# First weight groups in parts, splits moved at the layer seams, a reordered routing chain

### What is the reference?

```python
h = concatenate([meta, x])
for layer in range(2):
    xn = rmsnorm(h, norm_mix_g[layer])
    q, k, v, u = split(xn @ w_in[layer])         # 8 query heads, 2 key/value heads of 64; 512 pooling channels
    a = chunk_window_attention(q, k, v, attn_sinks[layer])
    p = multiscale_pool(u, pool_w[layer], pool_scale[layer])
    h = h + concatenate([a, p]) @ w_out[layer]
    xn = rmsnorm(h, norm_ffn_g[layer])
    if layer == 0:
        f = (silu(xn @ w_gate) * (xn @ w_up)) @ w_down           # 1024 -> 3584 -> 1024
    else:
        top_vals, top_idx = top_k(xn @ w_router, 2)               # of 8 experts
        gates = softmax(top_vals)
        f = sum_e gate_e * swiglu(xn, w_gate[e], w_up[e], w_down[e])
    h = h + f
return rmsnorm(h[16:], final_norm_g)
```

### What does the change do?

- The input and weight group 0 are loaded in four parts each, in turns; group 1 in two halves. ScalarE and VectorE split them part by part. Group 0's products go by input tile with both column halves inside, and wait per quarter.
- Fewer fillers: four instead of seven at the start, waiting for the constants alone; those around the routing are gone.
- The turn of v comes after group 2; layer 0's square sum after group 1. Splits of groups 2, 3, 4 and 5, and of the dense block's second group, move in ScalarE's and VectorE's order. Tables are loaded by small warming activations.
- Routing: the places come from two products instead of three, the totals from two more behind them on another bank; `posa` is gone (slot numbers start at 1000 instead). The gathered halves are scaled and split as each comes, ahead of the gates. GpSimd's copy of h_tok waits for the gathered split.

```diff
-            for b in range(2):
-                sp.dma_start(h_t[:, 4 * b:4 * b + 4, :], x_t[:, 4 * b:4 * b + 4, :]).then_inc(x_loaded[b], 16)
-            load(0, w_mix[0, 0])
-            load(1, w_mix[0, 1])
+            for q in range(4):
+                part = slice(PART * q, PART * (q + 1))
+                sp.dma_start(h_t[:, 2 * q:2 * q + 2, :], x_t[:, 2 * q:2 * q + 2, :]).then_inc(x_loaded[q], 16)
+                sp.dma_start(raw[:, 0, part], w_mix[0, 0, :, part]).then_inc(
+                    early_loaded[q] if q < 3 else loaded[0], 16)
+            sp.dma_start(raw[:, 1, 0:GW // 2], w_mix[0, 1, :, 0:GW // 2]).then_inc(early_loaded[3], 16)
+            sp.dma_start(raw[:, 1, GW // 2:], w_mix[0, 1, :, GW // 2:]).then_inc(loaded[1], 16)
...
             pool.wait_ge(x_tok_ready, 2 * NT)
+            pool.wait_ge(xg_lo_ready, 2)
             pool.tensor_copy(h_tok[:], x_tok[:]).then_inc(h_tok_ready, 1)
...
-                square_sum(2 * l)
+                if l:
+                    square_sum(2 * l)
...
-                    if gg == 0:
-                        pe.wait_ge(proj_evicted, 6 * l + 2)
-                        for i, (c0, c1) in enumerate(KEY_BLOCKS):
-                            mm = pe.transpose(bank[0:c1 - c0, FILL[2], i * P:(i + 1) * P], v_t[:, c0:c1], ident[:])
-                        mm.then_inc(v_turned, 1)
+                    if l == 0 and gg == 0:
+                        square_sum(0)
+                pe.wait_ge(proj_evicted, 6 * l + 2)
+                for i, (c0, c1) in enumerate(KEY_BLOCKS):
+                    mm = pe.transpose(bank[0:c1 - c0, FILL[2], i * P:(i + 1) * P], v_t[:, c0:c1], ident[:])
+                mm.then_inc(v_turned, 1)
...
             pe.wait_ge(consts_built, CONSTS)
-            pe.wait_ge(xn_lo_ready, 4)
-            keep_clock(7, 7)
+            keep_clock(7, 4)
...
-            keep_clock(HEAD_OUT, 2)
             pe.wait_ge(tok_square_sum, KT - 1)
...
             pe.wait_ge(route_step, CHOSEN)
-            pe.matmul(bank[:, 4, 0:8], before[:], chosen[:, 0, :], start=True, stop=True)
-            pe.matmul(bank[:, 4, 8:16], before[:], chosen[:, 1, :], start=True, stop=False)
-            pe.matmul(bank[:, 4, 8:16], ones[:], chosen[:, 0, :], start=False, stop=True)
-            pe.matmul(bank[:, 4, 16:24], ones[:], chosen[:, 0, :], start=True, stop=False)
-            pe.matmul(bank[:, 4, 16:24], ones[:], chosen[:, 1, :], start=False,
-                      stop=True).then_inc(places_psum, 1)
-            keep_clock(3, 3)
+            pe.matmul(bank[:, 4, 0:16], before[:], chosen[:].rearrange("p t e -> p (t e)"), start=True, stop=True)
+            pe.matmul(bank[:, 4, 8:16], ones[:], chosen[:, 0, :], start=False, stop=True,
+                      skip_group_check=True).then_inc(places_psum, 1)
+            for t in range(NT):
+                m = pe.matmul(bank[:, 3, 0:8], ones[:], chosen[:, t, :], start=t == 0, stop=t == NT - 1)
+            m.then_inc(totals_psum, 1)
...
             gather(0)
-            keep_clock(3, 3)
...
+            gained(0, 1)
+            gathered_rest(0, 0)
+            gained(1, 2)
+            gathered_rest(0, 1)
+            split(MOE + 2)
             dve.wait_ge(gap_exp_ready, NT)
...
-            gained(0, 1)
             dve.wait_ge(route_step, GATED)
             gates_of(0)
             end = dve.value_load(rounds[0:1, 0:1], min_val=EXPERTS, max_val=2 * EXPERTS)
-            gathered_rest(0, 0)
-            gathered_rest(0, 1)
-            split(MOE + 2)
```

More of the change, by code:

```diff
@@ L59 @@
 OUT_BANK = (3, 4, 5, 6, 0, 1, 2, 7)
-GAP, CHOSEN, ROUTED = 5, 11, 17
-GATED = 24
+GAP, CHOSEN, PLACED, ROUTED = 5, 11, 12, 16
+GATED = 23
+PART = GW // 4
 AHEAD = 2
@@ L82, in build @@
         meta_sink = sb("meta_sink", [HD, 4])
-        warm = sb("warm", [P, 5])
+        warm = sb("warm", [P, 8])
         pw = sb("pw", [P, 2 * POOL_GROUPS, P])
@@ L163, in build @@
             y_lo = r("y_lo", [P, 2, 512], F32R)
-            lg, top, oh1, oh2, ga, gb, chosen, posa = (
+            lg, top, oh1, oh2, ga, gb, chosen = (
                 r(n, [P, NT, EXPERTS]) for n in
-                ("lg", "top", "oh1", "oh2", "ga", "gb", "chosen", "posa"))
+                ("lg", "top", "oh1", "oh2", "ga", "gb", "chosen"))
             top_at = r("top_at", [P, NT, EXPERTS], U32)
@@ L174, in build @@
             rounds = r("rounds", [P, 1], I32)
-        x_loaded = [sem("x_loaded0"), sem("x_loaded1")]
+        x_loaded = [sem(f"x_loaded{q}") for q in range(4)]
+        early_loaded = [sem(f"early_loaded{q}") for q in range(4)]
+        early_hi_ready = sem("early_hi_ready")
+        early_lo_ready = sem("early_lo_ready")
         consts_loaded = sem("consts_loaded")
@@ L243, in build @@
         places_psum = sem("places_psum")
+        totals_psum = sem("totals_psum")
         pick_ready = sem("pick_ready")
@@ L388, in _ @@
             pool.memset(mask[:], 0.0).then_inc(consts_built, 1)
-            pool.iota(slot_no[:], [[1, P]], base=0, channel_multiplier=0,
+            pool.iota(slot_no[:], [[1, P]], base=1000, channel_multiplier=0,
                       allow_small_or_imprecise_dtypes=True).then_inc(consts_built, 1)
@@ L408, in _ @@
             pool.wait_ge(consts_built, CONSTS)
-            pool.affine_select(band0[:], band0[:], [[0, POOL_GROUPS], [1, BAND]], ALU.is_ge, 0.0, base=0,
-                               channel_multiplier=-1).then_inc(bands_built, 1)
             for g in range(POOL_GROUPS):
@@ L416, in _ @@
                                    ALU.min).then_inc(bands_built, 1)
+            pool.affine_select(band0[:], band0[:], [[0, POOL_GROUPS], [1, BAND]], ALU.is_ge, 0.0, base=0,
+                               channel_multiplier=-1).then_inc(bands_built, 1)
             pool.wait_ge(bands_built, 5)
@@ L486, in project @@
                 g0 = MIX1 * l
[L487 to L492, removed]
+                if l == 0:
+                    whi, wlo = (w[:, 0, :].rearrange("p (k m) -> p k m", k=KT) for w in (w_hi, w_lo))
+                else:
+                    whi, wlo = weights(g0, "p (k m) -> p k m", k=KT)
+                for k in range(KT):
+                    pe.wait_ge(xn_lo_ready, KT * 2 * l + k + 1)
+                    if l == 0 and k < 6:
+                        pe.wait_ge(early_lo_ready, k // 2 + 1)
+                    elif l == 0:
+                        wait_rest(pe, 0)
+                    for c in range(2):
+                        cols = slice(c * P, (c + 1) * P)
                         m = split_product(bank[:, c, 0:L], whi[:, k, cols], wlo[:, k, cols],
                                           xn_hi[:, k, :], xn_lo[:, k, :], k == 0, k == KT - 1)
-                    m.then_inc(proj_part if c == 0 else weights_done, 1)
-                square_sum(2 * l)
+                        if k == KT - 1:
+                            m.then_inc(proj_part if c == 0 else weights_done, 1)
+                if l:
+                    square_sum(2 * l)
                 qc = out_cols(l)
                 for gg in range(2):
-                    whi, wlo = weights(g0 + 1 + gg, "p (c k m) -> p c k m", c=2, k=KT)
+                    g = g0 + 1 + gg
+                    whi, wlo = (w[:, g % SPLIT, :].rearrange("p (c k m) -> p c k m", c=2, k=KT) for w in (w_hi, w_lo))
                     for c in range(2):
+                        if g == 1 and c == 0:
+                            pe.wait_ge(early_lo_ready, 4)
+                        else:
+                            wait_rest(pe, g)
                         for k in range(KT):
@@ L734, in _ @@
             logits(5)
+            logits(6)
             turn_hidden_state(4)
-            turn_hidden_state(5)
-            logits(6)
-            turn_hidden_state(6)
             logits(7).then_inc(logits_psum, 1)
-            turn_hidden_state(7)
-            keep_clock(HEAD_OUT, 2)
+            for k in range(5, KT):
+                turn_hidden_state(k)
             pe.wait_ge(tok_square_sum, KT - 1)
@@ L890, in project @@
                 g0 = MIX1 * l
+                split(g0 + AHEAD)
                 rms_of(2 * l)
-                for g in range(3):
-                    split(g0 + g + AHEAD)
+                split(g0 + 3)
+                split(g0 + 4)
                 act.wait_ge(v_turned, l + 1)
@@ L898, in project @@
                 act.activation(v_tok[:, 2, :], bank[:, FILL[2], 2 * P:3 * P], ACT.Copy).then_inc(v_evicted, 1)
-                split(g0 + 5)
+                act.activation(warm[:, 5 + l:6 + l], eps[:], ACT.Exp)
             def warm_sqrt(n):
@@ L972, in attention @@
                         pool_high(l, 3)
-                    if s == 2:
+                    if s == 1:
+                        split(MIX1 * l + 5)
+                    elif s == 3:
                         split(MIX1 * l + 6)
@@ L978, in attention @@
                         split(MIX1 * l + 8)
+            act.wait_ge(consts_built, CONSTS)
+            warm_sqrt(2)
             act.wait_ge(gain_loaded, 16)
```

(84 more changed lines are left out.)

### What does the profiler show before the change?

How to read it: one execution, slowest core, us unless ns; L and a number is a source line. 1 busy time by engine, 2 the same in 40 slices (tenths; PEclk the granted TensorE clock), 3 DMA queues, 4 the chain that set the end, 5 groups by cost and what they waited for, 6 DMA issues and landing times.

```text
span 1487.9 us, 21726 instructions
## 1 busy us (share of the span) xinstructions
PE 1451.0 (98%) x8058; PEld 1249.0 (84%) x8058; DVE 1164.5 (78%) x1009; ACT 939.9 (63%) x810; POOL 20.0 (1%) x43
## 2 busy tenths in 40 slices
PE   6999999999999999999999999999999999999997
PEld 6899999999898887888788788878878878887885
DVE  5576666666665888888898898898898889888886
ACT  4454333334545767767776776777677677677775
POOL 3000000000001000000000000000000000000000
PEclk9999999999999999999999999999999999999999
DMA  9234544544414989999898998989889898988991
GB/s 360 96 114 157 183 170 170 175 176 160 142 58 162 358 332 355 348 339 364 339 361 329 346 356 334 371 329 375 331 328 370 337 344 347 359 345 339 362 373 75
DMA packets 58588, 419.16 MB, mean 282 GB/s; under 512 B 7088, under 2 KB 7088, under 8 KB 7856
## 3 DMA queue, kind: packets, MB, share of 16 engines
q1 hardware_dynamic: 58544, 418.54, 74.2%
HBM read 417.46 MB, written 1.05 MB: 281 GB/s over the span
## 4 chain that ended last, share of the span: by engine, by line
PE 89%; DVE 3%; ACT 3%; issue 3%; DMA 0%; DVEq 0%; ACTq 0%; SPq 0%
PE bank L451 27%; PE bank L453 26%; PE bank L452 26%; ACT w_hi L873 2%; PE bank L769 2%; PE bank L821 2%; DVE w_lo L1154 1%; PE bank L616 1%; DVE xg_lo L1471 1%; PE bank L599 1%; PE bank L588 1%; PE bank L537 0%; DMA raw<-w_mix 0%; PE bank L779 0%; PE bank L780 0%
## 5 line engine op out<-in xcount | busy, mean ns | idle before, releaser
L1154 DVE TENSOR_TENSOR w_lo<-raw,w_hi 128x2048 fp32r<-128x2048 f32 x396 | 900.0, 2289 | 229.1 <-ACT w_hi L873 228.4
L873 ACT ACTIVATE w_hi<-raw 128x2048 fp32r<-128x2048 f32 x396 | 755.7, 1915 | 198.8 <-PE bank L453 197.7
L451 PE MATMUL bank<-w_hi,xg_hi 128*128 128x512 f32 x896 | 354.8, 396 | 3.2 <-DVE w_lo L1154 2.8
L453 PE MATMUL bank<-w_hi,xg_lo 128*128 128x512 f32 x896 | 349.7, 390 | 0.0
L452 PE MATMUL bank<-w_lo,xg_hi 128*128 128x512 f32 x896 | 349.1, 390 | 0.0
L451 PEld LDWEIGHTS bank<-w_hi,xg_hi 128*128 128x128 f32 x896 | 168.4, 188 | 39.7 <-issue 5.8
L453 PEld LDWEIGHTS bank<-w_hi,xg_lo 128*128 128x128 f32 x896 | 168.2, 188 | 35.7
L452 PEld LDWEIGHTS bank<-w_lo,xg_hi 128*128 128x128 f32 x896 | 168.4, 188 | 33.4
L451 PE MATMUL bank<-w_hi,ht_hi 128*128 128x512 f32 x448 | 179.7, 401 | 2.2 <-DVE w_lo L1154 2.2
L451 PE MATMUL bank<-xn_hi,w_hi 128*128 128x272 f32 (+1 forms) x608 | 179.8, 296 | 1.6 <-DVE h_t L1290 1.1
L453 PE MATMUL bank<-w_hi,ht_lo 128*128 128x512 f32 x448 | 177.6, 397 | 0.0
(11 more groups left out here) (189 smaller groups left out, 1263.7 us busy)
## 6 DMA issues: line engine op xcount, KB each, us to landing
raw<-w_moe SPq DMA_DIRECT2D x336, 1024.0 KB, 5.2
raw<-w_ffn SPq DMA_DIRECT2D x42, 1024.0 KB, 4.8
raw<-w_mix SPq DMA_DIRECT2D x18, 1024.0 KB, 6.8
h_t<-x_t SPq DMA_DIRECT2D x2, 544.0 KB, 4.6
out<-n_tok SPq DMA_DIRECT2D x2, 512.0 KB, 2.7
pw<-pool_w SPq DMA_DIRECT2D x1, 512.0 KB, 13.1
g_final<-final_g SPq DMA_DIRECT2D x1, 512.0 KB, 14.5
router<-w_router SPq DMA_DIRECT2D x1, 32.0 KB, 13.6
```

The costliest lines, as they stand in the source:

```text
L451: pe.matmul(o, a_hi, b_hi, start=start, stop=False)
L453: return pe.matmul(o, a_lo, b_hi, start=False, stop=stop)
L873: act.activation(w_hi[:, g % SPLIT, :], raw[:, g % RAW, :], ACT.Copy).then_inc(hi_ready, 1)
L1154: dve.tensor_tensor(w_lo[:, g % SPLIT, :], raw[:, g % RAW, :], w_hi[:, g % SPLIT, :].bitcast(F32), ALU.subtract).then_inc(lo_ready, 1)
```

### How long did it take before?

| quantity | before |
|---|---|
| median of three runs | 1488.68 us (1488.1 to 1489.47) |
| profiled execution, its time and its span | 1489.91 us, 1487.9 us |
| TensorE busy, of the span | 1451.0 us (98%) |
| VectorE and ScalarE busy | 1164.5 us and 939.9 us |
| TensorE busy from 530 to 1480 us (950 us) | 944.08 us |
| TensorE's waits in the first 130 us | 9.5 us for xn_lo (before the fillers), 2.6 us for v_t, 1.5 us for neg_max, 1.1 us for h_t, 0.8 us for the squares |
| granted clock, 31.7 to 38.0 us | 0.73 |
| granted clock, 451.5 to 459.6 us and 459.6 to 466.8 us | 0.71 and 0.85 |

### What was expected?

The prediction took TensorE, busy for 98% of the span, as the bound. Start and layer 0 11.5, layer 1 2.5, dense seam 0.5 and routing 5 us sum to 19.5 us less: 1469.2 us, range 1464.5 to 1475.

### What happened to the run time?

Faster: a run takes 1.0% less time than it did.

The changed kernel takes 1473.38 us (median of four runs, 1471.61 to 1474.1); the kernel before, measured again beside it, took 1488.39 us. The ratio is 0.9896, with an interval of 0.9883 to 0.9908: 15.0 us less. Both profiles lie at an end of their kernel's runs: after's four runs have spans from 1469.9 to 1472.4 us, and further runs of before had 1485.3 to 1487.7 us against the 1487.9 us of its profile. So the traces show some 3 us more than the medians, and differences between single traces are read with that in mind.

A forecast was written before the change was run, and what follows sets the result against it.

The forecast's parts named there:

- The experts: Expert part, nearly two thirds of the span: left as they are, with no gain counted.
- 7 for the seams: Layer seams: 4 us more in layer 0, 2.5 us in layer 1, 0.5 us for the seam to the dense block.
- The first product at 7.6 us instead of 15.14: Kernel start: with input and first weight group split in quarters, the first product runs 7.5 us earlier.
- just matches: Start, group 0: a feed of 1.5 us per quarter keeps up with twelve products at 0.126 us each.
- 4 us more in layer 0 from the turn of v, the maxima and the square sum: Layer 0: waits of 2.6, 1.5 and 0.8 us fall away, minus a later split; 11.5 us with the start.
- 3 us for the dense block's seam and layer 1: Layer 1's turn and maxima waits, 1.7 and 1.2 us, counted as 2.5 us; 0.5 us for the dense block's seam.
- 5 us for the routing: Routing before the experts: 1.6 us at "chosen", 3 us from products and filler, 1.5 us at the rest, minus 1 us.
- 4.6 were forecast: Routing up to the gather: 1.6 us from "chosen", 3 us from three fewer placing products and the filler holding the gather back.
- the first half's rest: Between gather and experts: it no longer waits for the gathered second half, worth 1.5 us.
- The copy of h_tok on GpSimd, moved later, gives 1 us back at the third expert split: Routing: the later copy collides with the third expert split and costs 1 us of the gain.
- The way to the slower side: a low clock without the fillers, to 1492 us: Start and first expert groups: low TensorE clock plus late small transfers eat the gain, ending at 1492 us; chance of slower 0.01.

### Why the time fell inside the range, and which term of the forecast failed

The measured 15.0 us come mainly from the reordered layer seams, next from the early start, and hardly from the routing. Each part alone on the old kernel: the seams 10.3 us (1477.82 us), the start in quarters 5.3 us (1482.83 us), the routing chain 1.3 us (1486.71 us). They add up to 16.9 us, near the 15.0 us of all together; the intervals, 1.3 to 2.5 us to either side, do not show an interaction. The experts, which the forecast left out as nearly two thirds of the span, take 69% of it (1021.1 of 1487.9 us in the old kernel's trace, with what follows them); no term hangs on that. Forecast were 19.5 us, to 1469.2 us; 1473.38 us lies inside the stated range of 1464.5 to 1475 us. That is in part luck, since the terms' errors offset each other: 7.5 us were forecast for the early start, 7 for the seams and 5 for the routing, and alone they were worth 5.3, 10.3 and 1.3 us.

- **The first product at 7.6 us instead of 15.14.** It came at 7.73 us, and the quarters fed TensorE without gaps in that trace. In three other runs with the same quarters TensorE waited 0.4, 1.5 and 2.0 us for the last quarter of group 0, so the feed that "just matches" has no margin. And the full 7.5 us are not what the start is worth alone. With the start alone TensorE waited those 2.0 us and then 2.7 us for the square sum, and 5.3 us were left.
- **4 us more in layer 0 from the turn of v, the maxima and the square sum.** The mechanism was right. In the old kernel TensorE stood 2.6 us for v_t because VectorE's chain (squares, split, reciprocal, v) ended after group 1; with the turn behind group 2 the same chain is hidden: v was ready at 31.62 us before and at 31.58 us with the seams alone, where TensorE no longer waited for it. The seams alone removed every one of these waits in layer 0. The old profile shows that such a wait can be charged twice, since the products behind the two waits ran at granted clocks of 0.50 and 0.59. Together, layer 0 was 13.6 us shorter in the traces than before (58.8 against 72.4 us to its output); the forecast had 11.5 us. Part of that is the old profile itself: with the routing chain alone changed and the old start kept, a trace reached the same point at 70.3 us, 11.5 us behind the changed kernel, which is the size that was forecast for the start and layer 0 together.
- **3 us for the dense block's seam and layer 1.** From layer 0's output to layer 1's it took 373.6 instead of 376.9 us, 3.3 us less, and the same 373.6 us with the seams alone on the old kernel; with the start alone it was 376.2 us.
- **5 us for the routing.** This is the step that failed: 1.3 us were measured. Its first half held. "chosen" fell from 1.80 to 0.18 us once GpSimd's copy was out of the way, and the gather began 5.2 instead of 10.7 us after the last output product, 5.5 us less where 4.6 were forecast. Its second half did not. The forecast said that the first expert product would follow the first half's rest (the low part of the gathered tokens' first half), worth 1.5 us. It did not read which credits that product waits for; a credit is a semaphore that an engine raises by an instruction of its own in its queue. ScalarE gives one only behind the gate exponentials and their table load of 1.28 us, which the change had moved behind the gathered halves. TensorE stood 3.7 us where it had stood 0.35 us in the old kernel, behind 1.5 us of fillers, and the next products ran at 1.2 GHz. Of the 5.5 us, 2.8 went between the gather's start and the experts (9.6 against 6.8 us): about 0.9 in the gather itself, whose first 3.7 us had a granted clock of 0.54, and 1.9 in the longer gap behind it. Another 1.6 went behind (1022.7 against 1021.1 us).
- **Is that credit the whole cause?** No. With the routing chain alone changed on the old kernel and ScalarE's and VectorE's credits given early, the first expert product came 3.7 us sooner than without, but the kernel took 1486.03 us against 1486.71: TensorE then waited 2.5 us for the fourth expert group's split, and lost clock again. The wait moved. What ends last is VectorE's order, in which the gates stand ahead of that split. Their exponentials, at 461.86 us, were in time: VectorE finished its third expert split only at 462.92 us. From there the first operation of the gates, 0.17 us of work on 2 columns in the old kernel, took 1.88 us beside GpSimd's copy; the other gates ended at 465.83 us, and VectorE's load of the round count left it idle for 1.12 us more before the fourth split. What moving the copy or that load would give was not tried. In the whole changed kernel, ScalarE's credit alone given early cut its wait from 3.7 to 1.0 us; a wait of 1.3 us for VectorE's credit behind the gates came instead, and the 1471.21 us are not clear of 1473.38 us.
- **The copy of h_tok on GpSimd, moved later, gives 1 us back at the third expert split.** It collided elsewhere. That split took its usual 2.28 us while GpSimd's copy stretched to 3.82 us; the gates' first operation behind it was the one held, 1.85 us.
- **The way to the slower side: a low clock without the fillers, to 1492 us.** The clock did fall around the routing, to 0.50, but it cost microseconds and not the gain. With eight pairs of fillers in the gap the first expert products ran at 0.23 us each and the rest of the kernel took 1.6 us less in the trace (1021.1 against 1022.7 us); the median, 1470.13 us, is not clear of the changed kernel's 1473.38 us by the intervals.

The Trainium skill, in "SBUF — State Buffer", section "Who interferes with whom", says that VectorE and GpSimd share one pair of ports as an exclusive lock, that a VectorE instruction with two SBUF inputs contends there with a GpSimd instruction that reads SBUF, and that in VectorE's 2-port modes the one that issues first has the pair for its whole instruction while the other blocks fully. The trace agrees with such a lock. The third expert split, which has two SBUF inputs, ends at 447.79 us, the copy, begun at 445.73 us in the record, ends at 449.55 us, some 1.8 us later and near the 1.89 us that it took in the old kernel, and the gates' first operation ends at 449.56 us.

### What carries over to other kernels?

At a seam, list what stands in each engine's queue ahead of the operation that another engine waits for: moving a dependent step (here the turn of v) one group later hid a chain that itself stayed as long, and the reordered seams together were worth about twice the start (10.3 against 5.3 us). When a chain is reordered, follow the credits too, the semaphores that are raised behind unrelated work; and when one is freed, look for the next operation in the same queue before counting the gain. Price an early start by the next wait behind it, not by the first product.

### What did the runs show of the hardware?

- A wait of TensorE does not always cost clock. Behind 2.6 us of waiting for v_t the old kernel ran at 0.50 from 31.7 to 35 us in one execution; in the run of the old kernel with the routing chain alone changed, with the same start code and the same 2.6 us wait, the clock is 1.00 from 28 to 40 us. Layer 0's output came at 72.4 and at 70.3 us, 2.1 us apart from one trace to the next, about as much as the spread of whole runs of the old kernel (2.4 us in spans). The half clock over those 3.3 us is worth some 1.7 us of it, by an estimate from the two clocks.
- In the start, small transfers can land unevenly: in a run of the changed kernel in which only ScalarE's credit before the experts was given earlier, some 440 us behind the start, the third input piece kept ScalarE waiting 1.50 us, where it did not wait in the changed kernel's own profile, and layer 0's output came at 61.0 instead of 58.8 us.
- VectorE's subtraction of 128 x 1024 took 2.11 us beside GpSimd's work on the bands, and 1.21 us at 15.77 us in that other run, where GpSimd's work had ended at 14.95 us. The difference of 0.9 us is close to the 0.98 us that TensorE waits at group 1 in the changed kernel.
